# Turning the first norm's roots into rows on TensorE before they are written to DRAM

**Profile.** The page is one execution under the profiler, slowest core; times in us unless marked ns, Lnnn a source line. Parts: engine busy times, 40 slices in busy tenths (PEclk is TensorE's granted clock), DMA queues, the critical chain, the costliest instruction groups (busy, mean ns, idle before and its releaser), DMA issues.

```text
span 2898.1 us, 63421 instructions; the slowest of 8 cores (2878.7 to 2898.1 us)
## 1 busy us (share of the span) xinstructions
PE 2637.2 (91%) x23181; PEld 1953.5 (67%) x23332; DVE 1473.7 (51%) x2548; ACT 1173.0 (40%) x1978; POOL 574.5 (20%) x369
## 2 busy tenths in 40 slices
PE   5666499999999999999999979989999999999996
PEld 3444277777777777777777756658888888864443
DVE  3434466655554455556566561257777677730003
ACT  3334453333345555554333344454444444431221
POOL 1000321211111011011111117581111111123222
PEclk8778699999999999999999999999999999999998
DMA  8996632232221112113222265417544444445544
GB/s 212 166 117 105 184 99 95 84 105 70 89 79 62 49 60 78 63 52 113 70 96 80 66 208 201 160 74 221 181 154 146 146 146 146 151 168 189 189 173 149
DMA packets 95983, 361.76 MB, mean 125 GB/s; under 512 B 15040, under 2 KB 32320, under 8 KB 73152
## 3 DMA queue, kind: packets, MB, share of 16 engines
q1 hardware_dynamic: 95680, 357.69, 40.3%
HBM read 331.58 MB, written 26.07 MB: 123 GB/s over the span
## 4 chain that ended last, share of the span: by engine, by line
PE 81%; DMA 10%; DVE 4%; issue 3%; ACT 1%; SPq 1%; POOL 1%; DVEq 0%; ACTq 0%; POOLq 0%
PE ps L1139 22%; PE ps L798 16%; PE ps L807 14%; PE ps L1155 9%; DMA sb_xp<-xr 5%; PE ps L928 4%; PE ps L953 4%; PE ps L1066 4%; PE ps L930 2%; DMA rk_d<-sb_rcol 2%; DMA sb_rk<-rk_d 1%; DVE sb_dacc L1528 1%; PE ps L1164 1%; PE ps L1028 1%; PE ps L960 1%
## 5 line engine op out<-in xcount | busy, mean ns | idle before, releaser
L1528 DVE TENSOR_TENSOR sb_dacc<-sb_P,sb_dacc 128x516 f32<-128x516 bf16 x576 | 432.7, 751 | 271.4 <-ACT sb_P L1226 165.2
L807 PE MATMUL ps<-sb_wv,sb_x 128*128 128x128 bf16 x7168 | 460.5, 223 | 37.3 <-DVE sb_VV L1568 34.7
L798 PE MATMUL ps<-sb_x,sb_wk 128*128 128x512 bf16 x1808 | 438.4, 381 | 38.1 <-POOL sb_wk L662 29.7
L807 PEld LDWEIGHTS ps<-sb_wv,sb_x 128*128 128x128 bf16 x7168 | 436.5, 100 | 51.7 <-issue 39.4
L798 PEld LDWEIGHTS ps<-sb_x,sb_wk 128*128 128x128 bf16 x1920 | 186.7, 98 | 210.4 <-issue 36.3
L928 PE MATMUL ps<-sb_q,sb_kT 128*128 128x258 bf16 (+1 forms) x1280 | 276.9, 273 | 20.4 <-ACT sb_P L1226 13.1
L1219 ACT ACTIVATE sb_P<-ps 128x516 bf16<-128x516 f32 x288 | 172.2, 599 | 295.4 <-PE ps L930 271.3
L1378 ACT ACTIVATE sb_y<-sb_t,sb_convb,sb_convw 128x512 f32<-128x512 f32 x176 | 143.3, 814 | 360.6 <-DVE sb_t L1709 360.5
L1155 PE MATMUL ps<-sb_aT,sb_wd 128*128 128x512 bf16 x1207 | 264.6, 379 | 1.3
L1225 ACT ACTIVATE sb_P<-ps,sb_fb,sb_rS 128x258 bf16<-128x258 f32 x320 | 181.2, 566 | 202.3 <-PE ps L928 166.4
L953 PE MATMUL ps<-sb_P,sb_VV 128*128 128x258 bf16 (+1 forms) x1280 | 247.7, 276 | 13.0 <-DVE sb_P L1498 6.2
(11 more groups left out here) (185 smaller groups left out, 3724.8 us busy)
## 6 DMA issues: line engine op xcount, KB each, us to landing
sb_ws<-wup SPq DMA_DIRECT2D x88, 1024.0 KB, 5.0
sb_stage<-wh SPq DMA_DIRECT2D x48, 1024.0 KB, 5.4
sb_ws<-wdn SPq DMA_DIRECT2D x64, 704.0 KB, 6.4
sb_xp<-xr SPq DMA_DIRECT2D x64, 512.0 KB, 19.9
sb_cs<-csk_d SPq DMA_DIRECT2D x64, 512.0 KB, 3.6
sb_ws<-wo SPq DMA_DIRECT2D x16, 1024.0 KB, 6.9
sb_cs<-csq_d SPq DMA_DIRECT2D x32, 258.0 KB, 2.7
sb_hT<-xh SPq DMA_DIRECT2D x4, 2064.0 KB, 33.2
```

The source lines that it names most:

```text
L798: ins = pe.matmul(ps[:, BANK[i], 0:n], lhsT=w[:, kc, :], rhs=src[:, kc, c0:c0 + n], start=(kc == 0), stop=(kc == KC - 1))
L807: ins = pe.matmul(ps[:, BANK[i], 128 * t:128 * t + 128], lhsT=src[:, kc, c0:c0 + 128], rhs=wvv[:, kc, :], start=(kc == 0), stop=(kc == KC ...
L1528: dve.tensor_tensor(out=dacc[:], in0=P[:], in1=dacc[:], op=ALU.add).then_inc(s_da, 1)
```

**Old kernel.**

| what | before |
|---|---|
| median of the runs | 2875.45 us |
| profiled execution | 2899.09 us |
| its span on the slowest core | 2898.1 us |
| spans of the eight cores | 2878.7 to 2898.1 us |
| granted TensorE clock of the cores, mean | 0.958 to 0.964 |
| TensorE busy (matmuls) | 2637.2 us, 91% |
| DVE busy | 1473.7 us, 51% |
| ScalarE busy | 1173.0 us, 40% |
| GpSimd busy | 574.5 us, 20% |
| DMA | 361.76 MB, mean 125 GB/s, queue 40.3% |

**Computes.**

```
xn = x * rsqrt(mean(x*x) + 1e-6) * attn_norm_g           # the first norm
proj = xn @ w_in           # q, k, v of 8 MoBA heads and 8 FoX heads, and z, a gate per FoX head
q, k of MoBA heads = rope(...)
o_moba = MoBA attention    # top 3 past blocks of 256 keys and the own block
o_fox = softmax(q k / sqrt(128) + sums of log_sigmoid(z + b_f)) v, causal
h = x + concat(o_moba, o_fox) @ w_o
h = h + cross_attention(rmsnorm(h), rmsnorm(mem))
h = h + conv_ffn(rmsnorm(h))
return rmsnorm(h)
```

**Change tried.** The roots of a group are turned from four columns to four rows by a matmul with an identity in f32 (`pe_turn`), into columns 128 to 255 of PSUM bank 7 (bank 2 for the last group), copied to SBUF by ScalarE (`act_row`) into one of two tiles `rowt`, and written to DRAM as four rows of 512 bytes. TensorE turns group g at step 4g + 5, after its other pieces and before the sums; ScalarE copies at step 4g + 6, after the root. The sums of steps 4g + 7 (from n = 7) wait for that copy. SP's writes and broadcasts stand elsewhere between the loads; a write also waits for the one before it to have landed. Q of head 0 moves from step 4g + 7 to 4g + 9. The identity is a new constant of 64 KB among the first loads, kept where `maskv` will be; `rowt` lies over the two tiles of biases, `fb`. So DVE's clearing of `maskv` waits for the last turn, the first two heads' biases wait for the last write to land, and the first scores wait for the last copy.

```diff
     if _g % 2 == 0:
-        PRO[4 * _g + 7] = [(0, 'Q', _g // 2)]
-PRO[33] = [(0, 'C', 0), (1, 'Q', 0)]
+        PRO.setdefault(4 * _g + 9, []).append((0, 'Q', _g // 2))
+PRO[33] += [(0, 'C', 0), (1, 'Q', 0)]
...
+RSTD_AT = [22, 30, 38, 46, 56]
+RROW_AT = [24, 40, 58]
...
+    identf = over("identf", [128, 128], F32, aMaskv)
+    rowt = [over("rowt%d" % i, [128, 128], F32, aFb + 640 * i) for i in range(2)]
...
     def sp_rstd(g):
-        sp.wait_ge(s_rs, 4 * g + 4)
-        sp.dma_start(out=rk_d[0:1, 512 * g:512 * g + 512].rearrange("a (t p) -> (a p) t", p=128), in_=rcol[:, 4 * g:4 * g + 4], allow_slow_non_contiguous=True).then_inc(s_rkout, 16)
+        sp.wait_ge(s_rowc, g + 1)
+        if g:
+            sp.wait_ge(s_rkout, 16 * g)
+        sp.dma_start(out=rk_d[0:1, 512 * g:512 * g + 512].rearrange("a (t p) -> (a t) p", p=128), in_=rowt[g % 2][0:4, :]).then_inc(s_rkout, 16)
...
             sp_x(i)
-            if i % 8 == 5 and i >= 13:
-                sp_rstd((i - 13) // 8)
-            if i % 16 == 15:
-                sp_rrow(i // 16)
+            if i in RSTD_AT:
+                sp_rstd(RSTD_AT.index(i))
+            if i in RROW_AT:
+                sp_rrow(RROW_AT.index(i))
+        sp_rstd(5)
+        sp_rstd(6)
+        sp_rrow(3)
         sp.wait_ge(s_sum, 2 * NT)
...
     def pe_sums(n):
         if n >= 2:
             pe.wait_ge(s_ln, n - 1)
+        if n >= 7 and n % 4 == 3:
+            pe.wait_ge(s_rowc, n // 4)
...
+    def pe_turn(g):
+        b = (7, 2)[g == 7]
+        pe.wait_ge(s_rs, 4 * g + 4)
+        pe.wait_ge(s_ln, 4 * g + 4)
+        pe.matmul(ps[0:4, b, 128:256], lhsT=rcol[:, 4 * g:4 * g + 4], rhs=identf[:], start=True, stop=True).then_inc(s_rowm, 1)
+
+    def act_row(g):
+        act.wait_ge(s_rowm, g + 1)
+        if g >= 2:
+            act.wait_ge(s_rkout, 16 * (g - 1))
+        act.activation(out=rowt[g % 2][0:4, :], in_=ps[0:4, (7, 2)[g == 7], 128:256], func=AF.Copy).then_inc(s_rowc, 1)
...
+        if n == 0:
+            pe.wait_ge(s_rowc, 8)
...
+            if n >= 5 and n % 4 == 1:
+                pe_turn(n // 4 - 1)
             if n < NT:
                 pe_sums(n)
...
+            if n >= 6 and n % 4 == 2:
+                act_row(n // 4 - 1)
...
         dve.wait_ge(s_C, 3)
+        if p < 2:
+            dve.wait_ge(s_rkout, 16 * 8)
...
                 dve.wait_ge(s_sum, 2 * NT)
+                dve.wait_ge(s_rowm, 8)
                 dve.memset(maskv[:], 0.0)
```

More of the change, by code:

```diff
@@ L216, in build_program @@
     pastb_d = din("pastbias", [128, 144]); past01_d = din("past01", [128, 144], BF16); own01_d = din("own01", [128, 144], BF16)
-    identb_d = din("identb", [128, 128], BF16); rperm_d = din("rperm", [128, 128], BF16); onesb_d = din("onesb", [128, 128], BF16)
+    identf_d = din("identf", [128, 128]); identb_d = din("identb", [128, 128], BF16); rperm_d = din("rperm", [128, 128], BF16); onesb_d = din("onesb", [128, 128], BF16)
     onesf_d = din("onesf", [128, 128]); triext_d = din("triext", [128, 130], BF16); hm_d = din("hm", [128, 4], BF16)
@@ L237, in build_program @@
     s_vw, s_rS = sem("V_of_first_two"), sem("key_scale")
+    s_rowm, s_rowc = sem("rstd_turned"), sem("rstd_row")
     s_kk, s_qq = sem("plain_k"), sem("plain_q")
@@ L311, in build_program @@
     dacc, aDacc = place("dacc", [128, 2, SQ], F32)
-    fb = [new("fb%d" % i, [128, 160], F32) for i in range(2)]
+    fb0, aFb = place("fb0", [128, 160], F32)
+    fb = [fb0, new("fb1", [128, 160], F32)]
     rrow = new("rrow", [128, 4, SQ], F32)
@@ L316, in build_program @@
     ksumb = new("ksumb", [128, 16], BF16)
-    gm = new("gm", [128, 9, 16], F32); m8 = new("m8", [128, 9, 8], F32); maskv = new("maskv", [128, 9, 32], BF16)
+    gm = new("gm", [128, 9, 16], F32); m8 = new("m8", [128, 9, 8], F32); maskv, aMaskv = place("maskv", [128, 9, 32], BF16)
     Cc = new("Cc", [128, 8, 32], F32); eref = new("eref", [128, 8, 4], F32); kbias = new("kbias", [128, 4, 8], F32)
@@ L532, in sp_before @@
         for t_, d_ in [(onesb, onesb_d), (gains, gains_d.rearrange("p (a b) -> p a b", a=5)), (bfr, bf_d),
-                       (wzf, wz_d.rearrange("p (a b) -> p a b", a=KC)), (xq, xq_d.rearrange("p (a b) -> p a b", a=KC))]:
+                       (identf, identf_d), (wzf, wz_d.rearrange("p (a b) -> p a b", a=KC)), (xq, xq_d.rearrange("p (a b) -> p a b", a=KC))]:
             sp.dma_start(out=t_[:], in_=d_).then_inc(s_first, 16)
@@ L699, in pool_before @@
         pool.memset(epsc[:], 1e-6).then_inc(s_eps, 1)
-        pool.wait_ge(s_first, 16 * 5)
+        pool.wait_ge(s_first, 16 * 6)
         pool.tensor_copy(out=wvz[:, :, 256:264], in_=wzf[:]).then_inc(s_eps, 1)
@@ L962, in pe_before @@
     def pe_before():
-        pe.wait_ge(s_first, 16 * 5)
+        pe.wait_ge(s_first, 16 * 6)
         for n in range(NPRO):
@@ L1262, in act_before @@
             if n == 0:
-                act.wait_ge(s_first, 16 * 5)
+                act.wait_ge(s_first, 16 * 6)
                 act.activation(out=sqq[:], in_=xq[:], func=AF.Square).then_inc(s_hsq, 1)
@@ L1579, in dve_before @@
     def dve_before():
-        dve.wait_ge(s_first, 16 * 5)
+        dve.wait_ge(s_first, 16 * 6)
         for n in range(NPRO + 1):
@@ L1851 @@
         "bfr": np.ascontiguousarray(np.tile(f(b_f).reshape(1, 8), (128, 1))),
-        "identb": np.eye(128, dtype=np.float32).astype(NPBF), "rperm": rp.astype(NPBF), "onesb": np.ones((128, 128), NPBF),
+        "identf": np.eye(128, dtype=np.float32), "identb": np.eye(128, dtype=np.float32).astype(NPBF), "rperm": rp.astype(NPBF), "onesb": np.ones((128, 128), NPBF),
         "onesf": np.ones((128, 128), np.float32), "trif": tri,
```

**Effect.** Change in run time: -3.0%.

The changed kernel takes 2793.81 us (median of 2 runs, 2783.51 and 2804.11) against 2875.45: a ratio of 0.970, 95% interval 0.963 to 0.977, so faster by about 82 us. Executions in which one die was disturbed throughout are left out of all comparisons here.

The account below looks back on a forecast made before the run. Eight writes of 512 elements were taken to hold the first stage's loads; without them TensorE bounds it, the last landing moving from 273 to 173 us: 2899.1 less 100 is 2799, less 23.6 carried over 2776 us, range 2758 to 2815.

Parts of the forecast that it names:

- Removed: eight writes of elements: First stage: each write holds the queue some 14 us with x loads behind it, 115 of the 273 us.
- T: End of first stage: landing of the last root write, 273.03 us before, forecast 168, or 173 with 5 us for pauses.
- Rival 4: Root writes: four rows land as late as 512 elements, 14.4 us, last broadcast 10 us late, 2885 us; chance 0.04.
- Rivals 1: First stage: loads stay the bound at a lower rate, 212 or 190 GB/s, giving 2796 or 2810 us; chance 0.10.
- Rivals 1 and 3: Its rival 3, first stage: HBM or the slots hold the loads, not the write; no change, 2875 us; chance 0.06.
- The sum at full clock: TensorE from tile 7's W at 56.5 us: 108.3 us of work, last turn ending at 164.8 us.
- the allowance: First stage: 5 us for unexplained TensorE pauses, moving the last write's landing from 168 to 173 us.
- The price of K and W: TensorE, first stage: W, 16 matmuls and sums per tile, 2.20 us; K, of two heads' keys, 3.47 us.
- Rival 2: First stage: TensorE stays at 1.2 GHz; no gain, or 2828 us if for half the stage; chance 0.08.
- the rule: TensorE clock, from the skill: matmuls per tile shorter than the wait for data start each tile cold, at 1.2 GHz.
- The end moves with T: Chain after the first stage: what moves 273 us moves the end by as much; the other 2,600 us stay untouched.
- 23.6 us carried from the profiled execution to the median: Whole kernel: the median before lay 23.6 us under the profiled execution, carried over from 2799 to 2776 us.

Follow-up runs that it names:

- experiment 1: Kernel before, without turns and at the old places, each write sending four 512-byte rows of a constant instead of the roots: 2782.75 us, ratio 0.9675.
- experiment 2: Changed kernel, turns and places kept, but all writes again as 512 elements of 4 bytes: 2901.72 and 2905.6 us, beside 2877 for the kernel before.
- experiment 4: Changed kernel, but roots written as 512 elements again, issued by ScalarE in its own queue instead of SP's: 2889.91 us, one execution.
- experiment 3: Changed kernel with rows and turns, but SP's writes and broadcasts back at the old places between the loads: 2809.5 us, ratio 0.976.
- experiment 5: Changed kernel, but the write of group 3 alone takes 512 elements of 4 bytes again: 2800.15 us, ratio 0.972.
- experiment 9: Changed kernel, last turn one step earlier, mask clearing and head 0's first stores later: 2779.43, 2780.03, 2785.92 and 2801.35 us, ratio 0.965.
- experiment 6: Changed kernel, but the writes of groups 1, 3, 5 and 7 take 512 elements of 4 bytes again: 2858.33 us, one execution.

**Why the prediction was right or wrong.**

The mechanism held: faster by over 2%, and the range, 2758 to 2815, has the time. The likeliest time was 18 us too low. That the 2799 forecast for the profiled execution lies within 5 us of its 2804.11 is luck: the first table load came 16 us later than forecast, and what follows it was 11 us shorter. By its own steps:

- **Removed: eight writes of elements.** Right. Without them 333 GB/s come between 43.5 and 64 us, and experiments 1 and 2 put the whole gain on the form of the write. "Stands behind it" in the queue was the wrong picture: experiment 4 shows that the DMA engines themselves are taken.
- **Added: rows.** I took 2.5 us to land for all eight, with bounds of 2.1 and 14.40. The last, alone, took 1.17 on core 0, below the lower bound, and only this one is a term of T; the first, between the loads, took some 8 us (55.90 to 64.11), where "2 to 3 us" was my sign of being right. Rival 4 is out, as it needs some 10 us for the last ones.
- **Moved places.** Right that SP finds the rows made in the loop. Against rows at the old places it is worth 24 us (experiment 3), which the sum had no term for.
- **TensorE becomes the bound.** Right: 102 to 103 of 103 us busy, and less K ends the stage earlier. Rivals 1 and 3 are out: no wait for x paces the stage, and the queue moves 220 to 238 GB/s there, which keeps TensorE full.
- **The sum at full clock.** The last turn, forecast for 164.8 us, ends at 165.71 on core 0; T, without the allowance, for 168, and the first table load stands at 167.53. A turn takes 0.33 us, where I took 0.3. ScalarE's copy takes 0.28 us, and no table load shows beside it.
- **The 5 us for pauses.** Wrong. Such pauses come with the writes that the change removes: one write of elements brings them (experiment 5), and core 0 pauses for 0.63 us in 103 without any.
- **The price of K and W.** This is the term that failed in the profiled execution. I priced them at 3.47 and 2.20 with the sums, from rows at the upper level, and weighed only 1.2 GHz against that. Core 3 had 0.81: K 4.37, W 2.33. My 108.3 us from 56.5 on, divided by 0.81, are 133.7, which would end the last turn at 190; it ended at 187.25. Since TensorE is now the bound, the 20 us reach the end in full. Rival 2's mechanism is out: W does not stand near 3.6 us from 57 us on, and on these cores the matmuls no longer wait for their data, which is what the rule weighed against the change needs. The 0.81 is nearest to what the Trainium skill ("TensorE: Matmul & The Clock Gate", section "Seeing it yourself") says of a peak-current limit that takes a whole die to 13/16 of its clock. Here 13/16 agrees with the 0.81, and the whole die does not: cores 0 and 1 of the same die had 1.00 from 57 to 160 us. Nor is it always a pair: in 2801.35 of experiment 9 all four cores of a die have a mean clock of 0.963 to 0.970. What brings it stays open.
- **The end moves with T.** Nearly right: from the first table load to the end of the span it was 2625 us before (2898.1 - 273.15), and is 2614 on core 3 and 2622 on core 0. For a still earlier T it fails where TensorE's stage does not end earlier too: experiment 1 has T some 10 us earlier and ends 3 us earlier, with GpSimd's clearing of the masks, which I had no term for, in its chain.
- **23.6 us carried from the profiled execution to the median.** Wrong. Before, the first table loads of the eight cores lay between 260.04 and 277.00 us in one execution; now six lie within 4 us and the rest is the clock. With that spread gone there is little for the slowest core to lose in one execution and not in another: executions without a slowed pair lie within 9 us of each other. Without the carry the forecast for one would have been 2799 with the allowance and 2794 without; they take 2786, with T at 165 to 169 us instead of 173 or 168 and up to 15 us less behind it. That the offset of before came from that spread is argued, not shown. A rival is the chip: the kernel before takes 2868.12 to 2885.16 us on one and 2880.67 to 2893.40 on another.

**What to carry to other kernels.**

Look at what a small DMA does to the bandwidth beside it, not at its bytes: 2 KB written as 512 elements cost the stage 6 to 11 us each (experiments 5 and 6), while a turn on TensorE of 0.33 us and a copy of 0.28 us make it four rows, which land in 1.17 us alone and in some 8 between the loads. Look at the queue of the instructions too: buffers that cover a hole in the data do not cover a hole there. When a producer moves later, move the DMA that waits for it, and what stands behind that DMA, too. And once an engine becomes the bound, price its work at each clock that rows have shown, since a clock that waits used to hide is then paid in full.

**What the runs showed of the hardware that was not expected.**

TensorE ran a whole stage at a granted clock of 0.81 on two of a die's four cores (the result and experiment 6), and in the other profiles did not, while busy for 103.00 of 103 us, and at 0.99 from 300 us on. And a write of single elements stops TensorE between two matmuls of one accumulation, up to 7.41 us, without any wait for data: on seven cores it stopped at the same place of the program and went on 0.8 to 1.6 us after a 16 KB packet of its instruction queue.
